# Both attentions of the second block with one run of projection products and one group of attention work per step

## The edit

A step's fill becomes one unbroken run. After it come, in one group, the transposes of both units, the outputs of the step before and the scores of the next step. The two units of a step have fixed score banks (4 and 5) and a transpose bank each (6 and 7). On ACT a step copies both transposes and then computes both exponentials of the next step; on DVE both maxima of the next step come before both divisions. With the sinks, the half waves are dealt anew over the steps (five pairs instead of seven before, and two halves left for the end), the turned values are copied first in their step on ACT, and the copies that rotate queries and keys for RoPE come behind the exponentials where the next step holds only one half (`swa_late`). At the end the last outputs stand between the two last halves. The forgetting attention's first two waves go to banks 0, 1 and 4, 5.

```diff
-SWA_FILL = ((2,), (3, 4), (5,), (6,), (7, 8), (9, 10), (11, 12), (13,), (14, 15), (16, 17), (18, 19), (20,), (21,), (22,), (23,), (24,))
+SWA_FILL = ((2,), (3, 4), (5,), (6,), (7, 8), (9, 10), (11,), (12,), (13, 14), (15, 16), (17,), (18,), (19,), (20,), (21,), (22,))
+SWA_LAST = (23, 24)
...
+def swa_late(k):
+
+    return SWA_HALVES[SWA_FILL[k][-1]][1] in ("kv", "q") and len(SWA_FILL[k + 1]) == 1
+
+
+def swa_bank(i):
+
+    return 1 - i if i < 2 else 3 - i % 2
...
-            pe.wait_ge(s("swa_probs"), 2 * SWA_STEPS * L + 2 * k - 1)
+            pe.wait_ge(s("swa_probs"), 2 * SWA_STEPS * L + 2 * k)
...
-                mm = pe.matmul(psum[:, 4 + (2 * k + h) % 3, b * 256 + (0 if blk else P):(b + 1) * 256],
+                mm = pe.matmul(psum[:, 4 + h, b * 256 + (0 if blk else P):(b + 1) * 256],
...
-        if u:
-            pe.wait_ge(s("swa_pt"), 2 * SWA_STEPS * L + u)
+        if u >= 2:
+            pe.wait_ge(s("swa_pt"), 2 * SWA_STEPS * L + u - 1)
         for j in range(0 if swa_unit(u)[1] else 1, 4):
-            mm = pe.transpose(psum[:, 7, j * P:(j + 1) * P], pr2[:, u % 2, j * P:(j + 1) * P], ident)
+            mm = pe.transpose(psum[:, 6 + u % 2, j * P:(j + 1) * P], pr2[:, u % 2, j * P:(j + 1) * P], ident)
...
-    swa_fill(0, 0, KT)
-    swa_fill(1, 0, KT)
+    swa_fill(0)
+    swa_scores(0)
+    swa_fill(1)
     for k in range(SWA_STEPS):
         g, m = divmod(k, SWA_PAIRS)
-        products = [(i, c) for i in SWA_FILL[k] for c in range(KT)]
-        parts = len(products) // 4
-
-        def fill(first, last):
-            for i in SWA_FILL[k]:
-                cs = [c for j, c in products[first:last] if j == i]
-                if cs:
-                    swa_fill(i, cs[0], cs[-1] + 1)
-
-        if k == 0:
-            fill(0, 1)
-            swa_scores(0)
-            fill(1, 5)
+        for j, i in enumerate(SWA_FILL[k]):
+            if j == 1 and m == 1 and g < GROUPS - 1:
+                pe.wait_ge(s("swa_pt"), 2 * SWA_STEPS * L + 2 * k)
+                swa_turn_v(g + 1)
+            swa_fill(i)
+        if m == 1 and g < GROUPS - 1:
+            pe.wait_ge(s("swa_v_out"), L * GROUPS + g + 2)
+        if k == 1:
+
+            pe.wait_ge(drained[0], swa + swa_drained(1)[1])
+        swa_turn(2 * k)
+        swa_turn(2 * k + 1)
+        if k:
+            swa_output(k - 1)
         if k + 1 < SWA_STEPS:
             swa_scores(k + 1)
-        if k == 0:
-            parts = 5
-        else:
-            fill(0, parts)
-        if m == 1 and g < GROUPS - 1:
-            pe.wait_ge(s("swa_pt"), 2 * SWA_STEPS * L + 2 * k)
-            swa_turn_v(g + 1)
-            fill(parts, 2 * parts)
-            pe.wait_ge(s("swa_v_out"), L * GROUPS + g + 2)
-            swa_turn(2 * k)
-            fill(2 * parts, 3 * parts)
-        else:
-            swa_turn(2 * k)
-            fill(parts, 3 * len(products) // 4)
-        if k:
-            swa_output(k - 1)
-        swa_turn(2 * k + 1)
-        fill(3 * len(products) // 4, len(products))
+    swa_fill(SWA_LAST[0])
     swa_output(SWA_STEPS - 1)
+    swa_fill(SWA_LAST[1])
...
-    pe.wait_ge(drained[1], fox + 2)
-    wave_t(fox, 0, xhi, xlo, first_bank=2)
     pe.wait_ge(s("fox_read"), L * GROUPS + 1)
-    wave_t(fox + 1, 1, xhi, xlo, first_bank=0)
+    wave_t(fox, 0, xhi, xlo, first_bank=0)
+    wave_t(fox + 1, 1, xhi, xlo, first_bank=4)
...
     fox_scores(0)
     for k in range(STEPS):
         g, m = divmod(k, PAIRS)
-        fill = half_wave(fox_wave(g, m), m % 2, m >= 6 and g < GROUPS - 1)
-        if k == 0:
-            fill(0, 3)
+        half_wave(fox_wave(g, m), m % 2, m >= 6 and g < GROUPS - 1)
+        fox_turn(2 * k)
+        fox_turn(2 * k + 1)
+        if k:
+            fox_output(k - 1)
         if k + 1 < STEPS:
             fox_scores(k + 1)
-        fill(0 if k else 3, 4)
-        fox_turn(2 * k)
-        fill(4, 6)
-        if k:
-            fox_output(k - 1)
-        fox_turn(2 * k + 1)
-        fill(6, 8)
+    half_wave(4 * GROUPS, 0, False)
     fox_output(STEPS - 1)
-    for half in range(2):
-        half_wave(4 * GROUPS, half, False)(0, KT)
+    half_wave(4 * GROUPS, 1, False)
...
     swa_half_out(0)
-    swa_half_out(1)
     swa_expo(0)
     swa_expo(1)
+    swa_half_out(1)
     for k in range(SWA_STEPS):
         g, m = divmod(k, SWA_PAIRS)
         if m == 1 and g < GROUPS - 1:
             swa_v_out(g + 1)
-        for u in (2 * k, 2 * k + 1):
-            if u + 2 < 2 * SWA_STEPS:
-                swa_expo(u + 2)
-            swa_turned_out(u)
-            if u % 2 == 0 and len(SWA_FILL[k]) == 2:
-                swa_half_out(SWA_FILL[k][0])
-        swa_half_out(SWA_FILL[k][-1])
-        if m == 0 and g:
+        for i in SWA_FILL[k][:-1]:
+            swa_half_out(i)
+        swa_turned_out(2 * k)
+        swa_turned_out(2 * k + 1)
+        if not swa_late(k):
+            swa_half_out(SWA_FILL[k][-1])
+        if k + 1 < SWA_STEPS:
+            swa_expo(2 * k + 2)
+            swa_expo(2 * k + 3)
+        if swa_late(k):
+            swa_half_out(SWA_FILL[k][-1])
+        if m == 1 and g:
             swa_y_hi(g - 1)
+    swa_half_out(SWA_LAST[0])
     swa_y_hi(GROUPS - 1)
+    swa_half_out(SWA_LAST[1])
...
-        for u in (2 * k, 2 * k + 1):
-            if u + 2 < 2 * STEPS:
-                fox_expo(u + 2)
-            fox_turned_out(u)
         half_out(fox_wave(g, m), m % 2)
+        fox_turned_out(2 * k)
+        fox_turned_out(2 * k + 1)
+        if k + 1 < STEPS:
+            fox_expo(2 * k + 2)
+            fox_expo(2 * k + 3)
         if m == 0 and g:
             fox_y_hi(g - 1)
+    half_out(4 * GROUPS, 0)
     fox_y_hi(GROUPS - 1)
-    for half in range(2):
-        half_out(4 * GROUPS, half)
+    half_out(4 * GROUPS, 1)
...
+    swa_divide(0)
+    swa_divide(1)
     for k in range(SWA_STEPS):
         g, m = divmod(k, SWA_PAIRS)
-        swa_divide(2 * k)
-        if k + 1 < SWA_STEPS:
-            swa_maxima(2 * k + 2)
-        swa_divide(2 * k + 1)
-        if k + 1 < SWA_STEPS:
-            swa_maxima(2 * k + 3)
-        if k:
+        if k and swa_late(k - 1):
             swa_use(SWA_FILL[k - 1][-1])
         if len(SWA_FILL[k]) == 2:
             swa_use(SWA_FILL[k][0])
+        if k + 1 < SWA_STEPS:
+            swa_maxima(2 * k + 2)
+            swa_maxima(2 * k + 3)
+        if not swa_late(k):
+            swa_use(SWA_FILL[k][-1])
+        if m == SWA_PAIRS - 1 and g < GROUPS - 1:
+            own.begin()
+        if k + 1 < SWA_STEPS:
+            swa_divide(2 * k + 2)
+            swa_divide(2 * k + 3)
         if m == 0 and g:
             swa_gated(g - 1)
         if m == 1 and g:
             split_y(fox_y[(g - 1) % 2], "swa", L * GROUPS + g - 1, g - 1)
-        if m == 0:
-            own.begin()
...
+    fox_divide(0)
+    fox_divide(1)
     for k in range(STEPS):
         g, m = divmod(k, PAIRS)
-        fox_divide(2 * k)
+        if m < 2:
+            fox_gate(g, m)
         if k + 1 < STEPS:
             fox_maxima(2 * k + 2)
-        if m in (1, 2):
-            fox_gate(g, m - 1)
-        fox_divide(2 * k + 1)
-        if k + 1 < STEPS:
             fox_maxima(2 * k + 3)
+            fox_divide(2 * k + 2)
+            fox_divide(2 * k + 3)
```

More of the change, by code:

```diff
@@ L786, in swa_turn_v, with swa_fill @@
                     mm.then_inc(s("swa_v"), 1)
-                def swa_fill(i, first, last):
+                def swa_fill(i):
                     w, kind, _, half = SWA_HALVES[i]
[L791 to L802, removed]
+                    n, p, dst = swa + w, w % 2, bank(swa_bank(i))
+                    if half == 0:
+                        start_wave(n, p, banks=False)
+                    if i < 2:
+                        pe.wait_ge(drained[0], swa + 4)
+                    elif i < 4:
+                        pe.wait_ge(drained[1], swa + 4)
+                    else:
+                        q, count = swa_drained(i - 2)
+                        pe.wait_ge(drained[q], swa + count)
+                    mm = tile_product(dst, p, half * KT, xhi, xlo, range(KT))
+                    mm.then_inc(wave_done if kind == "kv" or half else s("swa_half"), 1)
                 def swa_scores(k):
@@ L852, in _ @@
                 projection(base + W_PA, 0, lambda: swa_turn_v(0))
-                pe.wait_ge(drained[0], swa + 4)
-                pe.wait_ge(drained[1], swa + 4)
-                swa_fill(0, 0, KT)
-                swa_fill(1, 0, KT)
+                swa_fill(0)
+                swa_scores(0)
+                swa_fill(1)
                 for k in range(SWA_STEPS):
                     g, m = divmod(k, SWA_PAIRS)
-                    products = [(i, c) for i in SWA_FILL[k] for c in range(KT)]
-                    parts = len(products) // 4
-                    def fill(first, last):
-                        for i in SWA_FILL[k]:
-                            cs = [c for j, c in products[first:last] if j == i]
-                            if cs:
```

(45 more changed lines are left out.)

## What the kernel has to compute

```python
def second_block(x, ...):
    for layer in range(DEPTH):                       # DEPTH = 2
        h = rms_norm(x, norm_w[layer])
        proj = jnp.einsum('bsd,de->bse', h, w_in[layer])
        ...
        y_a = mamba2_branch(a_xbc, a_z, a_dt, ...)
        y_b = sliding_window_branch(b_q, b_k, b_v, b_z, sinks[layer], cos, sin)
        y_c = forgetting_attention_branch(c_q, c_k, c_v, c_f, c_z, f_bias[layer])
        branch = jnp.einsum('bsiw,iwd->bsid', jnp.stack([y_a, y_b, y_c], axis=2), w_proj[layer])
        g = jax.nn.sigmoid(gates.reshape(b, s, N_BRANCH, d) + gate_bias[layer])
        x = x + jnp.einsum('bsd,de->bse', jnp.sum(g * branch, axis=2), w_out[layer])
    return rms_norm(x, final_norm_w)

def sliding_window_branch(q, k, v, z, sinks, cos, sin):      # blocks of 128, window over two blocks
    q, k = rope(q, cos, sin), rope(k, cos, sin)
    scores = einsum('bnqkgd,bnskd->bnkgqs', qb, kb) * HEAD_DIM ** -0.5
    probs = softmax(concatenate([where(mask, scores, -inf), sink], -1))[..., :-1]
    return einsum('bnkgqs,bnskd->bnqkgd', probs, vb) * silu(z)

def forgetting_attention_branch(q, k, v, f_logit, z, f_bias):
    cum = cumsum(log_sigmoid(f_logit + f_bias))
    for i in range(4):                                       # query blocks of 128, keys 0 to end of block
        sc = einsum('bqhd,bkhd->bhqk', q_i, k[:end]) * scale + cum_i[..., None] - cum[:end]
        out_i = einsum('bhqk,bkhd->bqhd', softmax(where(causal, sc, -inf)), v[:end])
    return out * silu(z)
```

## Baseline

| | us |
|---|---|
| time, median of 3 runs (3517.36 to 3520.05) | 3519.72 |
| time of the profiled execution | 3517.43 |
| its span in the profile | 3515.6 |
| PE busy | 3395.2 (97%) |
| POOL busy | 2108.5 (60%) |
| DVE busy | 1566.9 (45%) |
| ACT busy | 851.1 (24%) |
| chain that ended last: PE | 85% |
| chain that ended last: DVE | 8% |
| granted TensorE clock | 0.994 |
| one row maximum of the forgetting attention, L2125, mean | 0.496 |
| one exponential of the forgetting attention, L1382, mean | 0.528 |

### Profiler output for the unedited kernel

The page is one execution under the profiler, slowest core; times in us unless marked ns, Lnnn a source line. Parts: engine busy times, 40 slices in busy tenths (PEclk is TensorE's granted clock), DMA queues, the critical chain, the costliest instruction groups (busy, mean ns, idle before and its releaser), DMA issues.

```text
span 3515.6 us, 49091 instructions
## 1 busy us (share of the span) xinstructions
PE 3395.2 (97%) x17054; PEld 2721.2 (77%) x17054; DVE 1566.9 (45%) x2898; ACT 851.1 (24%) x1723; POOL 2108.5 (60%) x2084
## 2 busy tenths in 40 slices
PE   8999999999999999999999999999999999999998
PEld 6778788887778788877887777777878877777776
DVE  6545531106555531117664552332566555423325
ACT  2123211002233211002223531332122235313321
POOL 7645577767555577764656646445855565564455
PEclk9999999999999999999999999999999999999999
DMA  3211122222211222222222212112212122121121
GB/s 133 90 61 66 71 96 95 96 96 94 75 61 71 72 96 95 96 96 82 75 71 85 73 73 84 72 61 73 93 66 84 60 88 80 63 94 61 61 72 72
DMA packets 40029, 281.41 MB, mean 80 GB/s; under 512 B 4832, under 2 KB 5344, under 8 KB 6464
## 3 DMA queue, kind: packets, MB, share of 16 engines
q1 hardware_dynamic: 38880, 277.96, 22.0%
q10 hardware_dynamic: 992, 1.31, 0.1%
HBM read 277.16 MB, written 2.10 MB: 79 GB/s over the span
## 4 chain that ended last, share of the span: by engine, by line
PE 85%; DVE 8%; issue 3%; ACT 2%; POOL 1%; DMA 0%; DVEq 0%; ACTq 0%; SPq 0%; POOLq 0%
PE banks L370 20%; PE banks L372 20%; PE banks L371 20%; PE banks L619 2%; PE banks L621 2%; PE banks L620 2%; PE banks L920 1%; PE banks L944 1%; PE banks L931 1%; PE banks L413 1%; PE banks L590 1%; PE banks L415 1%; PE banks L414 1%; PE banks L923 1%; PE banks L732 1%
## 5 line engine op out<-in xcount | busy, mean ns | idle before, releaser
L333 POOL TENSOR_SCALAR whi<-raw 128x512 fp32r<-128x512 f32 x1040 | 721.4, 703 | 1373.6 <-PE banks L372 1145.2
L338 POOL TENSOR_TENSOR wlo<-raw,whi 128x512 fp32r<-128x512 f32 x1040 | 1431.2, 1386 | 0.0
L370 PE MATMUL banks<-xhi,whi 128*128 128x512 f32 x2832 | 1160.9, 410 | 44.1 <-POOL wlo L338 21.1
L372 PE MATMUL banks<-xhi,wlo 128*128 128x512 f32 x2832 | 1110.7, 392 | 0.0
L371 PE MATMUL banks<-xlo,whi 128*128 128x512 f32 x2832 | 1107.6, 391 | 0.0
L370 PEld LDWEIGHTS banks<-xhi,whi 128*128 128x128 f32 x2832 | 535.2, 189 | 174.1 <-issue 54.9
L372 PEld LDWEIGHTS banks<-xhi,wlo 128*128 128x128 f32 x2832 | 533.4, 188 | 117.4
L371 PEld LDWEIGHTS banks<-xlo,whi 128*128 128x128 f32 x2832 | 535.5, 189 | 105.8 <-issue 8.2
L370 PE MATMUL banks<-yhi,whi 128*128 128x512 f32 x544 | 215.2, 396 | 14.1 <-DVE ylo L1690 5.6
L372 PE MATMUL banks<-yhi,wlo 128*128 128x512 f32 x544 | 212.5, 391 | 0.0
L371 PE MATMUL banks<-ylo,whi 128*128 128x512 f32 x544 | 212.5, 391 | 0.0
(11 more groups left out here) (285 smaller groups left out, 4562.5 us busy)
## 6 DMA issues: line engine op xcount, KB each, us to landing
raw<-weights SPq DMA_DIRECT2D x260, 1024.0 KB, 4.8
x<-x_in SPq DMA_DIRECT2D x4, 512.0 KB, 8.1
out<-merged SPq DMA_DIRECT2D x1, 2048.0 KB, 6.3
rot<-const SPq DMA_DIRECT2D x1, 512.0 KB, 11.8
rot<-const ACTq DMA_DIRECT2D x1, 512.0 KB, 3.8
wide_mask<-const ACTq DMA_DIRECT2D x1, 384.0 KB, 5.3
wide_mask<-const SPq DMA_DIRECT2D x1, 256.0 KB, 12.2
cst<-const SPq DMA_DIRECT2D x1, 232.0 KB, 9.4
```

What stands on the lines that cost most here:

```text
L333: pool.tensor_scalar(whi[p][:, w], raw[p][:, w], 1.0, 1.0, ALU.mult, ALU.mult).then_inc(s("hi_written"), 1)
L338: return pool.tensor_tensor(wlo[p][:, w], raw[p][:, w], whi[p][:, w].bitcast(F32), ALU.subtract)
L370: pe.matmul(dst, whi[p][:, w], hi[:, k, :], start=start and i == 0, stop=False)
L372: mm = pe.matmul(dst, wlo[p][:, w], hi[:, k, :], start=False, stop=stop and last_k)
```

## Measured

New time over old: 0.9897, so faster.

The changed kernel takes 3482.55 us (median of 4 runs, 3477.78 to 3486.62) against 3518.98 us before: 36.4 us or 1.0% less, ratio 0.9897 with an interval of 0.9882 to 0.9913. The runs of a kernel spread over 3 to 12 us, so shares of a few us are read from stages of the profiles and not from medians.

The account below looks back on a forecast made before the run. TensorE, busy 97% of the span, was taken to set the time, with the number of matmuls unchanged. From 3519.7 us, 26 us of gains came off and 6 us of new waits went on: 3500 us, range 3487 to 3514.

Parts of the forecast that it names:

- fewer breaks: Both attentions, two layers: fewer entries into and exits from runs of fill; 14 us forgetting, 10 us sinks.
- 2 at the end of an attention: End of an attention: the last outputs now stand behind half a wave, some 2 us gained.
- 6 us lost to new waits: Both attentions: a step's whole chain must fit one run of 5.5 us; 6 us taken off, single-half sinks' steps lacking slack.
- 0.22 us a step in the forgetting attention: Forgetting steps: two entries and one exit less some of it saved; 64 steps in two layers give 14 us.
- 0.33 in the sinks': Sinks' steps: the scores also pay an exit, so about 0.33 us in each of 32 steps, 10 us.
- the chain of a sinks' step takes 5.4 us: Sinks' attention: maxima, exponentials, scalings and small steps of both units take 5.4 us, leaving single-half steps no slack.
- the step that was named as the worst: Sinks' attention: single-half steps have no slack within 5.5 us, least of all after a rotation of queries.
- the chain fitted into its half wave: Forgetting attention: two maxima, an exponential and a division take some 3.8 us, which fits one run of 5.5 us.

## Looking back

### Why the prediction was right in direction and too small

The forecast was 3500 us: 26 us gained (24 by fewer breaks, 2 at the end of an attention), 6 us lost to new waits, in all some 20 us. Measured were 36.4 us, and the time of 3482.55 us lies below the forecast range of 3487 to 3514.

**The main cause.** The gain has two halves of about the same size, and only one was forecast in the main. Fewer breaks between projection products and attention products gave 9.2 us per layer (5.9 in the forgetting stage, 3.3 in the sinks'), 18 us in both layers. Waits of TensorE that the old order had and the new one has not gave 9.0 us per layer (7.1 in the sinks' stage, from 12.5 to 5.4, and 1.9 ahead of the forgetting stage, from 35.5 to 33.6), the other 18 us. The forgetting stage has one wait of 0.4 us in either kernel, so its 5.9 us (274.5 to 268.6) are breaks; the 3.3 us are what waits leave over of the sinks' stage's 10.4 (206.0 to 195.6), with one short fall of the clock in either. The line between the halves is good to about half a microsecond per layer: a wait is counted from the modelled end of the matmul before, 0.39 us after its start, while without a wait the next one starts 0.23 us after it, and the new order has 8 waits instead of 11.

**That a break costs in itself was right, its size a little high.** It was taken as 0.22 us a step in the forgetting attention and 0.33 in the sinks', 24 us; the stages give 5.9 / 32 = 0.18 and 3.3 / 16 = 0.2, 18 us. Putting one break more into 25 of the 32 steps, with no wait in the stage, made the forgetting stage 4.8 us per layer longer, 0.19 us each. In the sinks' attention 14 more breaks added 2.0 us of matmul time, 0.14 each, while with the half waves dealt as before and all else changed matmul time fell by 6.3 us (193.50 to 187.21 us of PE busy), about 1.6 of it because the clock did not fall: 4.7 us, 0.29 a step. So 0.33 was the high end there. Why it was too high for the kernel as changed is open; that the first fill matmul behind the scores still holds its successor off, by 0.34 us instead of 0.23 in one such place, shows that the way out of the group still costs.

**The 2 us at the end of an attention were about right.** The first product behind the last outputs of the sinks' attention waited 1.5 us for VectorE in each layer before, and does not now; with the last outputs straight behind their transposes the wait was back at 1.5. That is 3.0 us, all in the sinks' attention; the forgetting attention had no such wait.

**The step that failed is the one on waits: only new ones were counted, for 6 us, and the old ones, but for those at the end of an attention, were put at nothing.** New waits did come: transposes wait for divisions, 4.9 us per layer, 9.8 in all, so 6 was low. What was left out is that the old order waited 12.5 us per layer in the sinks' stage and 1.9 ahead of the forgetting stage, 28.8 us in both layers. Against them stand the 10.8 us of waits that are there now. Of the old ones only those at the end of an attention had a term in the forecast. An example from the trace before, a second half wave that waits for its bank while DVE works off its queue in order:

```profile
2947.76 0.50 PE L370 MATMUL banks<-xhi,whi 128*128 128x512 f32 x1 [1.68 <-DVE yb L2065]
```

```profile
2944.91 0.55 DVE L2052 TENSOR_SCALAR work<-work,st 128x128 f32<-128x128 f32 x2
2945.83 0.49 DVE L2039 CUSTOM_DVE_ANT_0 banks<-banks,wide_mask,nsink 128x256 f32<-128x256 f32 x1 [0.37 <-DVE work L2052]
...
2946.24 0.59 ACT L1328 ACTIVATE yb<-banks 128x512 f32<-128x512 f32 x1
...
2947.02 1.28 DVE L2065 SCALAR_TENSOR_TENSOR yb<-yb,banks 128x512 f32<-128x512 f32 x2 [0.23 <-ACT yb L1328]
```

L2065, the product that frees the bank, stood behind the division and the maxima of an attention unit, and it also needed ScalarE's copy L1328, which came behind exponentials and a copy of transposes there. Both queues were free at nearly the same time (VectorE's last part of the maxima ended at 2946.78, the copy at 2946.83), so the one wait is owed to the order of both. The Trainium skill, "TensorE: Matmul & The Clock Gate", section "Architectural detail: the array is 16x 32x32, not 1x 128x128", says that ScalarE's and VectorE's queues are strictly first in, first out; the trace agrees: in both queues the records stand one behind the other, and PE waited 1.68 us for it. With the whole run ahead of the transposes these products are issued in their own step ahead of the divisions, and both rows of L2065 are gone. The trace of before had shown the hint, in the groups of its lines:

```profile
L370 PE MATMUL banks<-xhi,whi 128*128 128x512 f32 x2832 | 1160.9, 410 | 44.1 <-POOL wlo L338 21.1 <-DVEq L2011 6.7 <-DVE yb L2065 6.4
```

The 6.4 us for L2065 and the 6.7 for L2011 (four waits of 1.7, two of them at the starts of the sinks' stages and two ahead of the forgetting attention) are gone in the kernel after, 13.1 us that stood in no term of the sum.

**The waits that banks made were not foreseen either.** With the old banks at both starts the three waves ahead of the forgetting attention took 35.5 us instead of 33.6, in each layer; at the start of the sinks' stage they brought a wait of 1.6 us back, and the stage's waits rose by 0.9 us in one layer and 1.7 in the other. The diff showed the new banks; what they replace is a wait for DVE to read the last projection.

**The estimate that the chain of a sinks' step takes 5.4 us, and a single half wave 5.5, was about right; what makes some steps wait had no term in it.** The chain is maxima, exponentials and divisions of both units; counted here from the first matmul of the fill to the end of the last division, it took 5.0 to 5.5 us in five of the ten steps whose fill is a single half wave (in the eleventh, the first of the stage, another half wave runs straight ahead of it), and none of these waits. The other five took 6.3 to 8.6 us, and they hold all of the 4.9 us. In each of the five, operations on VectorE ran 1.5 to 2.4 us longer than elsewhere, while POOL split a wave (the last section has the rows); in the five that do not wait, nothing was delayed so. Less these delays four of the five chains would be 4.5 to 5.5 us. The fifth is the step that was named as the worst, the one after a rotation of queries: there (after, second layer) DVE does the RoPE first, and the maxima (L2024) start at 2975.32, although the scores' last group began at 2972.42 and took 1.14 us:

```profile
2974.71 0.69 DVE L2015 TENSOR_TENSOR q<-q,rot_q 128x512 f32<-128x512 f32 x1
2975.32 0.48 DVE L2024 CUSTOM_DVE_ANT_0 banks<-banks,wide_mask,nsink 128x256 f32<-128x256 f32 x1
...
2978.82 0.62 DVE L2037 TENSOR_SCALAR work<-work,st 128x256 f32<-128x256 f32 x2
...
2980.38 1.75 DVE L2037 TENSOR_SCALAR work<-work,st 128x256 f32<-128x256 f32 x2
```

```profile
2982.24 0.66 PE L841 MATMUL banks<-cst,work 128*128 128x128 f32 x4 [2.04 <-DVEq L2040]
```

In the forgetting attention the chain fitted into its half wave, as forecast: no transposes wait there.

**Not every part of the change pays.** With the half waves dealt as before and everything else changed, the kernel took 3468.9 us, and the waits for divisions in the sinks' stage fell from 4.9 to 1.0 us per layer: the stage took 190.8 us instead of 195.6. The new deal has more steps with one half wave (11 of 16 instead of 9), and where POOL delays the divisions such a step's 5.5 us do not cover the chain, while two half waves do: with the old deal four steps with delays of 1.7 to 2.6 us had two half waves and did not wait. No run took the delays away, so their share is read from the traces and not tested. With the copies that rotate queries always ahead of the exponentials these waits were 7.0 and 7.5 us, so that order pays 2.1 to 2.6. With deal, first banks and copies' place all undone, the sinks' stage still took 198.3 us instead of 206.0, at a lower clock (0.98 against 0.99): one run and one group, with both maxima ahead of both divisions and ACT's order, carry most of it.

**What stays open.** Which part of the new order of DVE and ACT removes which old wait was not tried alone. The price of a break in the sinks' stage lies between 0.14 and 0.29 us by three ways of reading it. The mean granted clock differs between profiled executions by up to 0.006, and no run here set out to explain where it falls.

### What to carry to other kernels

When a change reorders work on the engine that bounds the kernel, list that engine's waits in the stage before, one by one, and ask of each whether the new order keeps it; here the new waits were 9.8 us and the old ones 28.8. A switch from one kind of matmul to another has a price that a timeline shows as the distance of starts, here 0.19 us for each break where it was measured alone, and joining small groups is worth it as long as the run that covers the other engines' chain is longer than the chain. Where fill must cover such a chain, its deal over the steps matters too: here steps with two half waves covered what steps with one did not, 4.8 us per layer. And a chain that just fits should be checked against what the other engines do meanwhile: here POOL, busy 60% of the time and never waited for in these steps, made VectorE's part of it up to 2.4 us longer.

### What the runs showed of the hardware that was not expected

The same 1870 to 1880 us of code ahead of the attentions took 1874.8, 1880.1 and 1872.1 us in three profiled executions, with mean granted clocks over the whole kernel of 0.994, 0.992 and 0.996. The clock falls to the lower of its two levels (1.2 of 2.4 GHz) for short stretches, though PE is busy 97% of the kernel. One of them in the trace after:

```profile
2983.60:2986.90 3.30, 3.30 (x14) 2.31 (x13) 1.04 (x5) 0.92 (x4) 3.29 (x4) 0.50 0.00 0
```

Just ahead of it stands PE's 2.04 us wait for the division. In the sinks' stages of all eight profiled kernels the picture is the same, though not strict. The clock fell ten times there, each time at the end of a wait of PE of 2.0 to 2.5 us or within 1.6 us behind it. In the five stages whose longest wait was 1.5 or 1.6 us it never fell. Three waits of 2.0, 2.1 and 2.5 us were not followed by a fall. No run changed a wait for the sake of it, and stretches elsewhere in the kernel were not looked at. The clock makes up to 8 us between executions of like kernels, as much as one of the parts studied here, so stages were compared and not only medians.

The two scalings of one unit (L2037) take 0.62 us in one place and 1.75 us in another, 1.6 us later. In the second POOL splits a wave:

```profile
2979.52 1.20 POOL L344 TENSOR_SCALAR whi<-raw 128x512 fp32r<-128x512 f32 x2 [9.53 <-PE banks L383]
2980.68 1.29 POOL L349 TENSOR_TENSOR wlo<-raw,whi 128x512 fp32r<-128x512 f32 x1
```

DVE's pair ends at 2982.13, just after POOL's L349 at 2981.97, and PE's 2.04 us wait hangs on it. It is no single case. In the sinks' stages of this trace the 74 scalings of 128x256 that ran beside no POOL operation took 0.34 to 0.36 us each. 22 ran beside one, and 18 of these took 0.70 to 1.41 us; every one of the 18 ended 0.14 to 0.15 us after an operation of POOL ended. The Trainium skill, "SBUF — State Buffer", section "SBUF: two separate sides", calls the port pair that VectorE and GpSimd share an exclusive lock, held for a whole instruction; these rows agree with it, though no run here took POOL's work away to show it.
